# A gated linear attention layer on eight cores: the attention's output made with channels in front, its mean squares by a product with ones, a square root on ScalarE and a reciprocal on VectorE

## The chip, the cores and the metric

One Trainium2 chip, all 8 cores, one launch. Each core takes one of the 8 sequences of the batch (4096 tokens of 1024 channels); nothing passes between cores. The metric is the time of the slowest core in microseconds (us). Engines: TensorE (PE, with its weight loads as PEld), VectorE (DVE), ScalarE (ACT), GpSimd (POOL), SyncE (SP, which only issues DMAs).

## The reference

Per sequence, with B = 8, S = 4096, D = 1024, 4 heads, keys 128 and values 256 wide per head, chunked in the reference by 64:

```python
h = rmsnorm(x, g_norm) * (1.0 + scale[:, None]) + shift[:, None]
z = h @ w_in
(pv, pg, q, k, v, gg, a_low, mg_pool, mg_gla) = jnp.split(z, SPLIT_POINTS, axis=-1)
pooled = causal_multiscale_pool(pv)
mixed = jnp.einsum('bsgc,gcd->bsgd', pooled, w_pool_group).reshape(B, S, POOL_WIDTH)
y_pool = mixed * pool_scale * jax.nn.silu(pg)
log_a = jax.nn.log_sigmoid((a_low @ w_alpha_up + b_alpha)) / GLA_GATE_NORMALIZER
o = gla_chunked(q, k, v, log_a)          # (B, S, heads, 256)
o = rmsnorm(o, g_gla_head).reshape(B, S, GLA_VAL_DIM)
y_gla = o * jax.nn.silu(gg)
merged = (jax.nn.sigmoid(mg_pool) * (y_pool @ w_pool_out)
          + jax.nn.sigmoid(mg_gla) * (y_gla @ w_gla_out))
out = merged @ w_out
return x + gate[:, None] * out           # then rmsnorm with g_final
```

What the change touches is the one line `o = rmsnorm(o, g_gla_head)`, a norm over the 256 values of each head, and how o reaches the product with w_gla_out.

## The kernel before, in words

The sequence is worked in 4 phases (`NP`) of 1024 tokens, in two halves `a` of 512. All matrices are bf16, all sums in PSUM are fp32. `all_stages` (L121) writes one list of stages, keys (stage, phase, index), and each engine walks the same list in order and does its part of each stage; semaphores, counted per stage, tie the engines together. An engine never leaves its order. So where a stage stands in the list sets what waits behind it on every engine.

Each phase has a front (`front`: the decay gates al, up, ln and scan; v, then q and k), a middle (`middle`, L66) and a back (`back`: wgo, the merge, wo, and the next phase's transposed x). The middle has 96 dense groups, each one product of eight 128x512 matmuls (`product`, L371): groups 0 to 15 are gg (Silu by ScalarE), 16 to 47 pv and pg (pv copied and pg through Silu by ScalarE; pooled by VectorE at stage win, a scan and a scalar_tensor_tensor, L741 and L743; multiplied by GpSimd at stage yp, L888; histories copied by GpSimd, L869 to L881), 48 to 63 mgp (Sigmoid, L588), 64 to 79 wpo (evicted by VectorE, L756), 80 to 95 mgg (Sigmoid, L593). In phase 0 a fold stage stands beside each gg group, and two ga products.

Between them stand the 8 attention chunks of 128 tokens. Chunk c starts at group b = 8 + 11c: kt (4 transposes of k, L476) and sc (4 score products, L482; masked by VectorE, L761) at b; o (L492 and L494), d (L500) and st at b + 2; nrm at b + 5; ot at b + 8. The stage o writes `pO`, PSUM banks 4 and 5, tokens in the partitions, 4 heads of 256 columns. In st ScalarE squares each head with an accumulator read (L606), GpSimd makes 1/sqrt(mean + eps) by a multiply-add and a pow (L893, L895); VectorE updates the state (L770) and ScalarE copies it to bf16 (L613). In nrm VectorE scales each head by it and by the broadcast gain (L778) into `on`. In ot TensorE transposes `on` in 8 pieces (L506) and VectorE multiplies them out of PSUM onto `sgg`, which holds Silu(gg) with channels in front (L784). The next phase's x comes in beside all this: stage xs squares it on ScalarE (L519), at groups 54, 59 and so on; xm scales it on VectorE (L658), at 56, 61 and so on.

PSUM banks are given out by `plan_banks` (L148): o has 4 and 5, d has 6 and 7, and from the first gg to the first wgo everything else takes banks 0 to 3, the one used longest ago; a TensorE stage waits until the bank's last user was evicted (`taken`). The wgo products of half a wait for the eviction of the last ot of that half (L461). Weights come in blocks of 1 MB through 5 slots, cast by GpSimd's DMA queue; x of the next phase is loaded by SyncE after the last yp of the phase, since it takes the pooling's place in `rw`.

```python
at.setdefault(b, []).extend([("sc", p, c)] if last else [("kt", p, c), ("sc", p, c)])
at.setdefault(b + 2, []).extend([("o", p, c), ("st", p, c)] if last else [("o", p, c), ("d", p, c), ("st", p, c)])
at.setdefault(b + 5, []).append(("nrm", p, c))
at.setdefault(b + 8, []).append(("ot", p, c))
```

Of the kernel before, what the change touches and what calls it, by code (L numbers as in the profile page):

```python
# [177 lines left out]
def build_nc():  # L178
# [7 lines left out]
    cols_d = din("cols", [128, 36])  # L186
# [3 lines left out]
    gh_d = din("g_gla_head", [256])  # L190
# [31 lines left out]
    with ExitStack() as es:  # L222
# [3 lines left out]
        def view(t, b0, shape, dt):  # L226
# [20 lines left out]
        gh_bc = sb("gh_bc", [128, 256], F32)  # L247
        cols = sb("cols_sb", [128, 36], F32)
# [53 lines left out]
        rows = [yo[m % NYO][:, :] if m < 8 * NP - 5 else view(r_w, 4096 * (m - 8 * NP + 5), (D,), F32) for m in range(8 * NP)]  # L302
        ps_bc, bg_bc = yo[0], yo[2]
# [6 lines left out]
                 "h_in", "h_out", "l_out", "wsum", "fix", "psw", "pl", "yp", "v_act", "g_up", "s_bf", "sq", "var", "rs", "on",  # L310
# [56 lines left out]
        def _(pe):  # L367
# [8 lines left out]
            for key in order:  # L376
# [82 lines left out]
                elif st == "wgo":  # L459
                    a, j = divmod(i, 8)  # L460
                    pe.wait_ge(S["ot_sb"], 8 * p + 4 * a + 4)  # L461
# [167 lines left out]
        def _(dve):  # L629
# [22 lines left out]
            for key in order:  # L652
# [51 lines left out]
                elif st == "fold":  # L704
                    b, k = divmod(i, 8)
                    if i == 0:
                        dve.wait_ge(S["bc_in"], 64)
# [6 lines left out]
                elif st == "ga":  # L714
                    dve.wait_ge(S["ga_ps"], n)
                    dve.wait_ge(S["bc_in"], 64)
# [55 lines left out]
                elif st == "nrm":  # L772
                    dve.wait_ge(S["rs"], n)
                    dve.wait_ge(S["sq"], n)
                    dve.wait_ge(S["bc_in"], 64)
                    for h in range(4):
                        hs = slice(h * 256, (h + 1) * 256)
                        m = dve.scalar_tensor_tensor(out=on[i % 2][:, hs], in0=pO[:, hs], scalar=rsq[:, i % 2, h:h + 1], in1=gh_bc[:, :], op0=ALU.mult, op1=ALU.mult)  # L778
                    m.then_inc(S["on"], 1)
# [38 lines left out]
        def _(pool):  # L818
            tz, to, tif, ttf = (pool_f[:, 128 * q:128 * (q + 1)] for q in range(4))
            pool.memset(tz, 0.0).then_inc(S["pool_set"], 1)  # L820
            pool.memset(to, 1.0).then_inc(S["pool_set"], 1)

# [222 lines left out]
```

## Time and profile before

| | |
|---|---|
| three timed runs | 1437.06 us median, 1265.6 to 1521.77 us |
| the profiled execution | 1265.0 us; span 1263.0 us on the slowest core (1260.7 to 1263.0 over the cores) |
| granted clock, mean of a core | 0.992 to 0.999 |
| TensorE / VectorE / ScalarE / GpSimd busy | 97% / 48% / 39% / 27% of the span |

The span runs from a core's first instruction to its last; the execution's own time has a little around it (2 us here). A matmul's record is longer than the step from one to the next, because they overlap; the step is read from start times. A few matmul records are missing from the trace, so a count of 15 or 47 stands for 16 or 48. "L373" is line 373 of the kernel before. A releaser in brackets is what ended the idle time before an instruction.

### The profile page before, as it was taken

How to read it: one execution, taken by the hardware profiler on the slowest of the kernel's cores; microseconds unless marked ns; L12 is line 12 of the kernel's file. 1: busy time of each engine (PE TensorE's matmuls, PEld its weight loads, DVE VectorE, ACT ScalarE, POOL GpSimd, SP SyncE). 2: the span in 40 equal slices, each digit the busy share in tenths (PEclk: the TensorE clock that was granted, in tenths of full speed). 3: DMA queues.
4: the chain of work that ended last, by engine and by line, in shares of the span. 5: the costliest groups of instructions: out<-in, count | busy, mean ns of one | idle time of the engine just before them, and what ended most of it. 6: DMA issues, size and time to landing. Idle time of an engine off the chain costs nothing.

```text
span 1262.7 us, 22056 instructions; the slowest of 8 cores (1260.7 to 1263.0 us)
## 1 busy us (share of the span) xinstructions
PE 1221.8 (97%) x6564; PEld 598.1 (47%) x6564; DVE 612.3 (48%) x1000; ACT 491.5 (39%) x1051; POOL 346.9 (27%) x529
## 2 busy tenths in 40 slices
PE   2799999999999999999999999999999999999997
PEld 2345554454444455454444454545444444545443
DVE  5453565446573246353556326544357423635236
ACT  3063445342154445544035344453315444442302
POOL 5000344114420045221432015521341103531043
PEclk9999999999999999999999999999999999999999
DMA  9996923896479424762268634364227931383103
GB/s 209 169 184 104 179 35 68 155 192 143 98 175 222 85 36 67 133 150 86 37 165 176 191 68 68 61 158 117 68 63 187 212 91 34 68 179 73 67 1 133
DMA packets 28751, 148.56 MB, mean 118 GB/s; under 512 B 3360, under 2 KB 3616, under 8 KB 17632
## 3 DMA queue, kind: packets, MB, share of 16 engines
q0 software_dynamic: 11376, 78.12, 38.5%
q1 hardware_dynamic: 17264, 69.04, 16.4%
q8 instruction: 60, 0.98, 0.3%
q14 instruction: 51, 0.42, 0.1%
HBM read 204.29 MB, written 20.97 MB: 178 GB/s over the span
## 4 chain that ended last, share of the span: by engine, by line
PE 93%; DMA 4%; DVE 1%; issue 1%; POOL 0%; ACT 0%; SPq 0%; DVEq 0%; POOLq 0%; ACTq 0%
PE ps L373 68%; PE ps L470 8%; PE ps L429 8%; DMA yp<-w_ada 1%; PE ps L506 1%; PE ps L492 1%; PE ps L494 1%; PE ps L500 1%; DMA rw<-x 1%; DMA rqk<-x 1%; PE ps L398 1%; PE ps L384 1%; PE ps L447 1%; PE ps L482 1%; PE ps L422 1%
## 5 line engine op out<-in xcount | busy, mean ns | idle before, releaser
L373 PE MATMUL ps<-hT,slot 128*128 128x512 bf16 x2944 | 652.7, 379 | 2.2 <-ACT t L588 1.6
L373 PEld LDWEIGHTS ps<-hT,slot 128*128 128x128 bf16 x2944 | 285.5, 98 | 330.2 <-issue 3.5
L824 POOL DMA_DIRECT2D slot<-w_blocks x70 | 41.6, 596 | 403.9 <-PE ps L373 284.5
L470 PE MATMUL ps<-slot,t 128*128 128x512 bf16 x512 | 119.5, 379 | 0.0
L373 PE MATMUL ps<-sgg,slot 128*128 128x512 bf16 x512 | 117.0, 379 | 0.0
L373 PE MATMUL ps<-yp,slot 128*128 128x512 bf16 x512 | 113.9, 379 | 0.0
L429 PE MATMUL ps<-slot,hT 128*128 128x512 bf16 x456 | 104.9, 379 | 0.0
L900 POOL TENSOR_TENSOR t<-t,tmp 128x512 bf16<-128x512 bf16 x64 | 76.0, 1188 | 90.6 <-DVE tmp L791 90.6
L626 ACT ACTIVATE junkf<-yo 128x1024 bf16<-128x1024 f32 x27 | 28.4, 1052 | 146.2 <-DVE yo L803 146.2
L703 DVE TENSOR_TENSOR rqk<-ps,rw 128x512 bf16<-128x512 f32 x64 | 44.2, 691 | 82.6 <-PE ps L373 56.2
L770 DVE SCALAR_TENSOR_TENSOR G_f<-G_f,decay,ps 128x256 f32<-128x256 f32 x124 | 51.3, 475 | 57.0 <-PE ps L500 57.0
L470 PEld LDWEIGHTS ps<-slot,t 128*128 128x128 bf16 x512 | 50.0, 98 | 59.7
L791 DVE TENSOR_TENSOR tmp<-ps,yp 128x512 f32<-128x512 f32 x64 | 44.2, 691 | 68.1 <-PE ps L373 62.2
L373 PEld LDWEIGHTS ps<-yp,slot 128*128 128x128 bf16 x512 | 49.8, 98 | 56.8
L888 POOL TENSOR_TENSOR yp<-rw 128x512 bf16<-128x512 f32 x64 | 73.5, 1164 | 10.8 <-ACT rw L579 10.4
L761 DVE TENSOR_TENSOR scs<-ps,trimask 128x512 bf16<-128x512 f32 x32 | 22.0, 689 | 111.3 <-PE ps L482 111.3
L373 PEld LDWEIGHTS ps<-sgg,slot 128*128 128x128 bf16 x512 | 49.2, 98 | 55.5
L429 PEld LDWEIGHTS ps<-slot,hT 128*128 128x128 bf16 x456 | 44.0, 98 | 55.3 <-issue 3.4
L756 DVE TENSOR_TENSOR t<-ps,t 128x512 bf16<-128x512 f32 x64 | 44.1, 690 | 48.0 <-PE ps L373 48.0
L593 ACT ACTIVATE yp<-ps 128x512 bf16<-128x512 f32 x64 | 37.8, 594 | 73.5 <-PE ps L373 73.2
L613 ACT ACTIVATE S_bf<-G_f,decay 128x256 bf16<-128x256 f32 x124 | 52.8, 496 | 29.2 <-DVE G_f L770 29.2
L579 ACT ACTIVATE rw<-ps 128x512 bf16<-128x512 f32 x64 | 38.1, 595 | 57.1 <-PE ps L373 50.5
(129 smaller groups left out, 1308.9 us busy)
## 6 DMA issues: line engine op xcount, KB each, us to landing
slot<-w_blocks POOLq DMA_DIRECT2D x70, 1024.0 KB, 12.0
rw<-x SPq DMA_DIRECT2D x29, 512.0 KB, 9.1
yo<-x SPq DMA_DIRECT2D x27, 512.0 KB, 6.5
y<-yo SPq DMA_DIRECT2D x27, 512.0 KB, 5.0
slot<-wscr SPq DMA_DIRECT2D x12, 1024.0 KB, 5.3
rv<-x SPq DMA_DIRECT2D x4, 512.0 KB, 8.3
rqk<-x SPq DMA_DIRECT2D x4, 512.0 KB, 12.2
sgg<-w_ada POOLq DMA_DIRECT2D x4, 512.0 KB, 15.5
```

Of the source, the lines that this page charges most:

```text
L373: m = pe.matmul(bk(key), lhsT=slot[:, k, j * 128:(j + 1) * 128], rhs=rhs3[:, k, :], start=(k == 0), stop=(k == 7))
L429: m = pe.matmul(bk(key), lhsT=hT[s // 4][:, k, (s % 4) * 128:(s % 4 + 1) * 128], rhs=sl[:, k, :], start=(k == 0), stop=(k == 7))
L470: m = pe.matmul(bk(key), lhsT=t1[s // 4][:, k, (s % 4) * 128:(s % 4 + 1) * 128], rhs=sl[:, k, :], start=(k == 0), stop=(k == 7))
L579: act.activation(out=spg[i % 4], in_=bk(key), func=AF.Silu).then_inc(S["pg_sb"], 1)
L613: m = act.activation(out=S_bf[:, h, :], in_=G_f[:, h, :], func=AF.Copy, scale=decay[:, p % 2, h, i:i + 1])
L703: dve.tensor_tensor(out=(qd if st == "q" else kinv)[:, i, :], in0=bk(key), in1=edge[m % 4], op=ALU.mult).then_inc(S[st + "_sb"], 1)
L756: dve.tensor_tensor(out=t1[a][:, j, :], in0=bk(key), in1=t1[a][:, j, :], op=ALU.mult).then_inc(S["wpo_sb"], 1)
L770: m = dve.scalar_tensor_tensor(out=G_f[:, h, :], in0=G_f[:, h, :], scalar=decay[:, pp % 2, h, pi:pi + 1], in1=pD[:, h * 256:(h + 1) * 256] ...
L791: dve.tensor_tensor(out=tmp[q % 3][:, :], in0=bk(key), in1=ypool[a][:, j, :], op=ALU.mult).then_inc(S["wgo_sb"], 1)
L824: pool.dma_start(out=slots[num[(p, b)] % NSLOT][:, :, :].rearrange("p k n -> p (k n)"), in_=wb_d[WROW[b]]).then_inc(slot_in["cast", num[(p ...
L888: pool.tensor_tensor(out=ypool[a][:, j, :], in0=pl[i % 3], in1=spg[i % 4], op=ALU.mult).then_inc(S["yp"], 1)
L900: pool.tensor_tensor(out=t1[a][:, j, :], in0=t1[a][:, j, :], in1=tmp[tmp_no[key] % 3][:, :], op=ALU.add).then_inc(S["mrg"], 1)
```

## The change

The stage o swaps its operands: v (or the state) becomes the stationary operand, in halves of 128 channels, and the scores (or q) the moving one, so that `pO` holds channels in the partitions and tokens in the columns. One ScalarE instruction squares all of it; GpSimd adds the two halves of each head; at b + 5 the stage ot is now one product of a 128x128 matrix of ones with these sums, which gives each token's sum of squares in every partition; ScalarE takes sqrt(sum/256 + eps) out of PSUM into `tmp[1]`. At b + 8, in nrm, VectorE takes the reciprocal in place, scales the two halves by it and by the gain (now two columns of `cols`), and multiplies the result onto `sgg`. There are no transposes of o, no pow, and no broadcast of the gain. `on` serves as the two scratch tiles, `tmp[1]` and `tmp[2]` are borrowed between wgo stages.

```diff
@@ middle
-        at.setdefault(b + 5, []).append(("nrm", p, c))
-        at.setdefault(b + 8, []).append(("ot", p, c))
+        at.setdefault(b + 5, []).append(("ot", p, c))
+        at.setdefault(b + 8, []).append(("nrm", p, c))
@@ tiles
+        ones = sb("ones", [128, 128], BF16)
...
+        osq, ysc = (on[q][:, :].rearrange("p (h e t) -> p h e t", h=4, e=2) for q in range(2))
+        osum = tmp[2][:, 0:256].bitcast(BF16).rearrange("p (h t) -> p h t", h=4)
+        root = tmp[1][:, :].rearrange("p (h t) -> p h t", h=4)
@@ TensorE
                 elif st == "wgo":
-                    pe.wait_ge(S["ot_sb"], 8 * p + 4 * a + 4)
+                    pe.wait_ge(S["yg"], 8 * p + 4 * a + 4)
...
                     for h in range(4):
-                        hs = slice(h * 256, (h + 1) * 256)
-                        m = pe.matmul(pO[:, hs], lhsT=scs[i % 2][:, h, :], rhs=vtok[:, i, hs], start=True, stop=(n == 1))
-                        if n > 1:
-                            m = pe.matmul(pO[:, hs], lhsT=qd[:, 4 * (i // 4) + h, c4], rhs=S_bf[:, h, :], start=False, stop=True)
+                        for e in range(2):
+                            ob = slice(h * 256 + e * 128, h * 256 + (e + 1) * 128)
+                            m = pe.matmul(pO[:, ob], lhsT=vtok[:, i, ob], rhs=scs[i % 2][:, h, :], start=True, stop=(n == 1))
+                            if n > 1:
+                                m = pe.matmul(pO[:, ob], lhsT=S_bf[:, h, e * 128:(e + 1) * 128], rhs=qd[:, 4 * (i // 4) + h, c4], start=False, stop=True)
...
                 elif st == "ot":
-                    pe.wait_ge(S["on"], n)
-                    for k in range(8):
-                        m = pe.transpose(out=pT[:, k, :], in_=on[i % 2][:, k * 128:(k + 1) * 128], identity=ident[:, :])
-                    m.then_inc(S["ot_ps"], 1)
+                    pe.wait_ge(S["osum"], n)
+                    pe.matmul(bk(key), lhsT=ones[:, :], rhs=osum.rearrange("p h t -> p (h t)"), start=True, stop=True).then_inc(S["ot_ps"], 1)
@@ ScalarE
+                elif st == "ot":
+                    act.wait_ge(S["ot_ps"], n)
+                    act.wait_ge(S["wal_sb"], 1)
+                    if n > 1:
+                        act.wait_ge(S["on"], n - 1)
+                    if i == 0 and p:
+                        act.wait_ge(S["mrg"], 16 * p)
+                    act.activation(out=tmp[1][:, :], in_=bk(key), func=AF.Sqrt, scale=1.0 / 256, bias=EPS).then_inc(S["ot_sb"], 1)
...
                 elif st == "st":
                     act.wait_ge(S["o_ps"], n)
-                    for h in range(4):
-                        hs = slice(h * 256, (h + 1) * 256)
-                        m = act.activation(out=on[i % 2][:, hs], in_=pO[:, hs], func=AF.Square, accum_out=ssq[:, i % 2, h:h + 1])
-                    m.then_inc(S["sq"], 1)
+                    if n > 1:
+                        act.wait_ge(S["osum"], n - 1)
+                    act.activation(out=on[0][:, :], in_=pO, func=AF.Square).then_inc(S["sq"], 1)
@@ VectorE
                 elif st == "nrm":
+                    a = i // 4
+                    dve.wait_ge(S["ot_sb"], n)
+                    if n > 1:
+                        dve.wait_ge(S["yg"], n - 1)
+                    dve.reciprocal(out=tmp[1][:, :], in_=tmp[1][:, :]).then_inc(S["rs"], 1)
                     dve.wait_ge(S["rs"], n)
-                    for h in range(4):
-                        hs = slice(h * 256, (h + 1) * 256)
-                        m = dve.scalar_tensor_tensor(out=on[i % 2][:, hs], in0=pO[:, hs], scalar=rsq[:, i % 2, h:h + 1], in1=gh_bc[:, :], op0=ALU.mult, op1=ALU.mult)
+                    for e in range(2):
+                        m = dve.scalar_tensor_tensor(out=ysc[:, :, e, :], in0=pO.rearrange("p (h e t) -> p h e t", h=4, e=2)[:, :, e, :], scalar=cols[:, 36 + e:37 + e],
+                                                     in1=root, op0=ALU.mult, op1=ALU.mult)
                     m.then_inc(S["on"], 1)
-                elif st == "ot":
-                    a = i // 4
-                    dve.wait_ge(S["ot_ps"], n)
+                    dve.wait_ge(S["on"], n)
                     dve.wait_ge(S["gg_sb"], 16 * p + 16)
-                    dve.tensor_tensor(out=sgg[a][:, :, c4], in0=bk(key).bitcast(BF16).rearrange("p (k t) -> p k t", t=128), in1=sgg[a][:, :, c4], op=ALU.mult).then_inc(S["ot_sb"], 1)
+                    dve.tensor_tensor(out=sgg[a][:, :, c4], in0=on[1][:, :].rearrange("p (k t) -> p k t", t=128), in1=sgg[a][:, :, c4], op=ALU.mult).then_inc(S["yg"], 1)
@@ GpSimd
                 elif st == "st":
                     pool.wait_ge(S["sq"], n)
-                    pool.tensor_scalar(out=rsq[:, i % 2, :], in0=ssq[:, i % 2, :], scalar1=1.0 / 256, scalar2=EPS, op0=ALU.mult, op1=ALU.add).then_inc(S["var"], 1)
-                    pool.wait_ge(S["var"], n)
-                    pool.tensor_tensor(out=rsq[:, i % 2, :], in0=rsq[:, i % 2, :], in1=mhalf[:, 0:4], op=ALU.pow).then_inc(S["rs"], 1)
+                    if n > 1:
+                        pool.wait_ge(S["ot_ps"], n - 1)
+                    pool.tensor_tensor(out=osum, in0=osq[:, :, 0, :], in1=osq[:, :, 1, :], op=ALU.add).then_inc(S["osum"], 1)
```

Besides, VectorE's first wgo eviction of a phase waits for the last norm of the phase, a memset of `ones` stands in GpSimd's head, and `cols` is two columns wider.

## Rows read from the trace of the kernel before

**Rows 1.** The page: busy time by engine, and the chain that ended last.

```profile
PE 1221.8 (97%) x6564; PEld 598.1 (47%) x6564; DVE 612.3 (48%) x1000; ACT 491.5 (39%) x1051; POOL 346.9 (27%) x529
...
PE 93%; DMA 4%; DVE 1%; issue 1%; POOL 0%; ACT 0%; SPq 0%; DVEq 0%; POOLq 0%; ACTq 0%
```

**Rows 2.** Waits of TensorE: who waited for whom, us in total, times, longest.

```profile
PE ps L373 <- ACT t L588: 1.3, 1, 1.3
```

**Rows 3.** Groups by line and shape, PE: xcount, busy us, mean ns, idle before.

```profile
L506 PE MATMUL ps<-ident,on 128*128 128x128 bf16 x256 | 19.5, 219 | 0.0
```

**Rows 4.** Timeline, PE: start us, length us, line, operation, out<-in, xcount.

```profile
471.75 0.39 PE L482 MATMUL ps<-rqk 128*128 128x128 bf16 x4
471.98 3.62 PE L373 MATMUL ps<-hT,slot 128*128 128x512 bf16 x16
...
517.82 0.27 PE L492 MATMUL ps<-rv,scs 128*128 128x256 bf16 x1
517.93 0.27 PE L494 MATMUL ps<-S_bf,rqk 128*128 128x256 bf16 x1
```

**Rows 5.** Groups by line and shape, ScalarE.

```profile
L606 ACT ACTIVATE on<-ps 128x256 bf16<-128x256 f32 x128 | 47.3, 384 | 25.8 <-PE ps L494 25.5 <-PE ps L492 0.3
...
L588 ACT ACTIVATE t<-ps 128x512 bf16<-128x512 f32 x64 | 37.4, 595 | 49.1 <-PE ps L373 48.8
...
L519 ACT ACTIVATE rw<-rw 128x1024 bf16<-128x1024 f32 x24 | 25.2, 1048 | 5.8 <-DMA rw<-x 5.8
...
L588 ACT ACT_TABLE_LOAD x4 | 5.1, 1283 | 4.5 <-PE ps L373 4.5
```

**Rows 6.** Groups by line and shape, VectorE.

```profile
L778 DVE SCALAR_TENSOR_TENSOR on<-ps,rsq,gh_bc 128x256 bf16<-128x256 f32 x128 | 52.9, 476 | 14.9 <-POOL rsq L895 14.8
...
L743 DVE SCALAR_TENSOR_TENSOR rw<-rw 128x512 f32<-128x512 f32 x50 | 34.6, 693 | 5.5
...
L741 DVE TENSOR_TENSOR_SCAN rw<-rw,lsum 128x512 f32<-128x512 f32 x26 | 33.3, 1282 | 37.3 <-POOL rw L869 29.6 <-POOL rw L873 6.1 <-ACT rw L574 1.7
...
L784 DVE TENSOR_TENSOR sgg<-ps,sgg 128x1024 bf16<-128x1024 bf16 x32 | 22.0, 688 | 61.2 <-PE ps L506 42.1 <-ACT sgg L564 19.1
```

**Rows 7.** Groups by line and shape, GpSimd.

```profile
L900 POOL TENSOR_TENSOR t<-t,tmp 128x512 bf16<-128x512 bf16 x64 | 76.0, 1187 | 90.6 <-DVE tmp L791 90.6
...
L895 POOL TENSOR_TENSOR rsq<-rsq,mhalf 128x4 f32<-128x4 f32 x32 | 37.3, 1166 | 5.0 <-POOL rsq L893 0.4
...
L893 POOL TENSOR_SCALAR rsq<-ssq 128x4 f32<-128x4 f32 x32 | 6.7, 209 | 139.7 <-ACT on L606 139.3
```

**Rows 8.** Timeline of the pv/pg stage of phase 1, VectorE, PE, GpSimd.

```profile
463.84 1.28 DVE L741 TENSOR_TENSOR_SCAN rw<-rw,lsum 128x512 f32<-128x512 f32 x1 [1.33 <-POOL rw L869]
465.23 0.69 DVE L743 SCALAR_TENSOR_TENSOR rw<-rw 128x512 f32<-128x512 f32 x1
...
468.69 0.69 DVE L743 SCALAR_TENSOR_TENSOR rw<-rw 128x512 f32<-128x512 f32 x1
...
476.96 10.31 PE L373 MATMUL ps<-hT,slot 128*128 128x512 bf16 x47
...
477.46 2.27 POOL L888 TENSOR_TENSOR yp<-rw 128x512 bf16<-128x512 f32 x2
479.82 0.19 POOL L893 TENSOR_SCALAR rsq<-ssq 128x4 f32<-128x4 f32 x1
```

**Rows 9.** Timeline of the wpo stage of phase 1, VectorE and PE.

```profile
552.50 0.69 DVE L756 TENSOR_TENSOR t<-ps,t 128x512 bf16<-128x512 f32 x1 [1.04 <-PE ps L373]
...
553.70 0.74 DVE L658 TENSOR_SCALAR rw<-rw,xrs 128x1024 bf16<-128x1024 f32 x1
...
558.01 0.39 PE L482 MATMUL ps<-rqk 128*128 128x128 bf16 x4
```

**Rows 10.** Timeline, PE, behind two waits (in brackets: idle before, releaser).

```profile
25.07 3.57 PE L398 MATMUL ps<-ident,rw 128*128 128x128 bf16 x32 [4.03 <-DVE rw L658]
...
527.51 3.61 PE L373 MATMUL ps<-hT,slot 128*128 128x512 bf16 x16 [1.31 <-ACT t L588]
```

More of the change, by code:

```diff
@@ L185, in build_nc @@
     x_d = din("x", [NTOK, D])
-    cols_d = din("cols", [128, 36])
+    cols_d = din("cols", [128, 38])
     bgate_d = din("b_gate", [D])
@@ L189, in build_nc @@
     ps_d = din("pool_scale", [D])
-    gh_d = din("g_gla_head", [256])
     wa_d = din("w_ada", [8, 128, 2048])
@@ L246, in build_nc @@
         gfin_bc = sb("gfin_bc", [128, D], F32)
-        gh_bc = sb("gh_bc", [128, 256], F32)
-        cols = sb("cols_sb", [128, 36], F32)
+        ones = sb("ones", [128, 128], BF16)
+        cols = sb("cols_sb", [128, 38], F32)
         sc_bf = sb("sc_bf", [128, 8], BF16)
@@ L309, in build_nc @@
                  "x_sq", "x_var", "x_rs", "x_xn", "adac", "mod", "ln", "scan", "dec", "edge",
-                 "h_in", "h_out", "l_out", "wsum", "fix", "psw", "pl", "yp", "v_act", "g_up", "s_bf", "sq", "var", "rs", "on",
+                 "h_in", "h_out", "l_out", "wsum", "fix", "psw", "pl", "yp", "v_act", "g_up", "s_bf", "sq", "osum", "rs", "on", "yg",
                  "mrg", "wog", "f_sq", "f_var", "f_rs", "f_y"]
@@ L706, in _ @@
                     if i == 0:
-                        dve.wait_ge(S["bc_in"], 64)
+                        dve.wait_ge(S["bc_in"], 48)
                         for g in range(4):
@@ L715, in _ @@
                     dve.wait_ge(S["ga_ps"], n)
-                    dve.wait_ge(S["bc_in"], 64)
+                    dve.wait_ge(S["bc_in"], 48)
                     dve.tensor_tensor(out=gate_bc[:, i * 512:(i + 1) * 512], in0=bk(key), in1=bg_bc[:, i * 512:(i + 1) * 512], op=ALU.add).then_inc(S["ga_sb"], 1)
@@ L789, in _ @@
                     dve.wait_ge(S["mgg_sb"], 16 * p + 2 * j + a + 1)
+                    if i == 0:
+                        dve.wait_ge(S["yg"], 8 * p + 8)
+                        dve.wait_ge(S["ot_ps"], 8 * p + 8)
                     tmp_free(dve, key)
@@ L821, in _ @@
             pool.memset(to, 1.0).then_inc(S["pool_set"], 1)
+            pool.memset(ones[:, :], 1.0)
             def cast(p, b):
@@ L890, in _ @@
                     pool.wait_ge(S["sq"], n)
-                    if n > 2:
-                        pool.wait_ge(S["on"], n - 2)
-                    pool.tensor_scalar(out=rsq[:, i % 2, :], in0=ssq[:, i % 2, :], scalar1=1.0 / 256, scalar2=EPS, op0=ALU.mult, op1=ALU.add).then_inc(S["var"], 1)
-                    pool.wait_ge(S["var"], n)
-                    pool.tensor_tensor(out=rsq[:, i % 2, :], in0=rsq[:, i % 2, :], in1=mhalf[:, 0:4], op=ALU.pow).then_inc(S["rs"], 1)
+                    pool.wait_ge(S["wup_sb"], 1)
+                    if n > 1:
+                        pool.wait_ge(S["ot_ps"], n - 1)
+                    if i == 0 and p:
+                        pool.wait_ge(S["mrg"], 16 * p)
+                    pool.tensor_tensor(out=osum, in0=osq[:, :, 0, :], in1=osq[:, :, 1, :], op=ALU.add).then_inc(S["osum"], 1)
                 elif st == "wgo":
@@ L1023, in make_in_maps @@
     shared = dict(
-        b_gate=f(b_ada[2048:3072]), g_final=f(inputs["g_final"]), pool_scale=f(inputs["pool_scale"][0]), g_gla_head=f(inputs["g_gla_head"][0]),
+        b_gate=f(b_ada[2048:3072]), g_final=f(inputs["g_final"]), pool_scale=f(inputs["pool_scale"][0]),
         w_ada=f(w_ada[:, 0:2048].reshape(8, 128, 2, 8, 128).transpose(3, 1, 2, 0, 4).reshape(8, 128, 2048)),
@@ L1028, in make_in_maps @@
         w_al=f(w_in[:, 5120:5136].reshape(8, 128, 16).transpose(1, 0, 2).reshape(128, 128)), w_alpha_up=f(inputs["w_alpha_up"][0]))
-    rest = [col(v) for v in (b_ada[0:1024], b_ada[1024:2048], f(inputs["g_norm"][0]), f(inputs["b_alpha"][0]))]
+    rest = [col(v) for v in (b_ada[0:1024], b_ada[1024:2048], f(inputs["g_norm"][0]), f(inputs["b_alpha"][0]), f(inputs["g_gla_head"][0]))]
     maps = []
```

9 lines of the change are left out of this document (removed).

## The prediction

> **What bounds the kernel now.** I read the page first. TensorE is busy 97% of the span and the chain that ended last is 93% TensorE [rows 1]; VectorE stands at 48%, ScalarE at 39%, GpSimd at 27%. So a change pays by TensorE work taken away and costs by waits put before a TensorE instruction; time on another engine costs nothing until its cover is used up. Next the waits of TensorE: behind the head, where it waits for x and the weights, the longest is 1.3 us on one ScalarE eviction [rows 2]. There is no slack that a new stall could use: each microsecond of it is a microsecond of span.
>
> The unit below is one of the 32 chunks (4 phases of 8). A chunk is spread over 11 groups of eight 128x512 matmuls; eight take 1.73 us (216 ns each: the 16 that start at 471.98 end after 3.62 us, the last record being about 0.38 us long [rows 4]). Groups of a phase's middle are numbered 0 to 95: 0 to 15 are gg, 16 to 47 pv and pg, 48 to 63 mgp, 64 to 79 wpo, 80 to 95 mgg. In these stages the products have only PSUM banks 0 to 3, taken in turn, also by kt, sc and ot; so an eviction may come about three groups late (5.2 us), and two where kt and sc or ot take banks in between.
>
> **TensorE's own work.** Per chunk the change removes 8 transposes (256 records [rows 3]), and turns 8 o matmuls of 256 columns into 16 of 128 columns. From one o matmul to the next it takes 110 ns (517.82 to 517.93), for the four 128x128 products of sc 0.23 us, 56 ns each, although each has its own weights [rows 4]. So o goes from 8 x 109 = 0.87 us to 16 x 55.5 = 0.89 us. ot goes from 8 x 55.5 = 0.44 us to one 512-column matmul of 0.216 us. Net -0.21 us a chunk, times 32 is -6.7 us. This lies on the path and is the whole gain. From the other side: if the weight load set the pace for 128 columns, o would cost more (a rival below).
>
> **ScalarE.** Four squares of 384 ns [rows 5], each with its accumulator read, go by at about 0.36 us apiece, 1.45 us in all; one square of 1024 elements is 1.05 us by the row of the x squares: -0.4 us. New is Sqrt over 512 elements from PSUM, 0.6 us like the sigmoid evictions of that size (595 ns), and a table load of 1283 ns [rows 5] ahead of it and another when the next Silu or Sigmoid comes, since today there are only 4 loads at that line, one a phase. That is at most 32 x 2 x 1.28 = 82 us, ScalarE from 39% to about 46%. Beside other work: Sqrt runs at group 5 after the chunk's start, and the next eviction comes at most 2.6 + 0.6 us late, against the 5.2 us that three banks give. I take nothing for it. Without that cover it costs what exceeds the banks. The Trainium skill's page "ScalarE: Activation LUTs", section "Rules for kernel authors", budgets about 2.7 us for each switch of set; the row's load is 1.28 us. By the page's figure the two switches are an estimated 5.4 us and the chunk would stall some tenths of a us, by the row it doesn't.
>
> **GpSimd.** It gives up a multiply-add (209 ns) and a pow (1166 ns) on 128x4, and takes one add of 128x512, 1.19 us by its like [rows 7]. Even. But TensorE now waits for it: the ones product stands at group 5, three groups (5.2 us) after o, where the transposes stood at group 8. Square 1.05 and add 1.19 fit into 5.2 us wherever GpSimd is free; it is not free in pv/pg.
>
> **VectorE.** Before: four scaled copies at group 5 (476 ns each [rows 6], 1.65 us as they overlap) and a 0.69 us product at group 8. After, all at group 8 in one block: reciprocal, two scalar_tensor_tensor of 128x512 (693 ns each [rows 6]), one product of 1024 bf16 (688 ns from PSUM [rows 6]; up to 1.3 us if two SBUF operands go element by element), and two waits on itself of 0.1 us. The block is R + 2.2 us.
>
> No row shows a reciprocal. Lower end: one pass of a 128x512 instruction, 0.69 us. Upper end, by the only function here that is not an add or multiply: GpSimd's pow against its multiply-add on the same 128x4 tile, 1166 to 209 ns, is 5.6 times; with some 0.1 us of fixed time taken off both it is 9.7 times [rows 7]. Times 0.69 us this gives 3.9 and 6.7 us. 
>
> (a) pv/pg, chunks 1 and 2. Phase 1, on the clock of the old trace: the pooling pair at 463.8 ends at 465.9 [rows 8]; with Sqrt 0.4 us behind, the block runs 466.4 to 472.5. The next pooling pair (1.28 + 0.69, 2.0 us [rows 6]) ends at 474.5, not 469.4. GpSimd's two yp products take 2.3 us and its copy of the next history 0.2: 476.9 (it can't do the latter earlier, it stands behind). Two more pairs: 480.9; the two yp products: 483.2; only then, in GpSimd's order, chunk 2's add: 484.5. TensorE has done its three groups after o at 481.9 (476.96 less one lost record, plus 5.2 [rows 8]): stall 2.6 us. The kernel before shows how thin it is already: the yp products at 477.46 hold the norm's GpSimd work of this chunk back to 479.82 [rows 8]. Then VectorE runs without a pause (state update, two pairs, block, two pairs) and gives chunk 3's scores at 499.5, wanted at 499.2: 0.3 us. 2.9 us a phase, 11.6 us; in phase 0 the block of chunk 0 begins after the last fold and holds sc back by another 1.0 us: 12.6 us.
>
> (b) wpo, chunk 5. VectorE evicts every group here. Group 70's eviction starts at 552.50 [rows 9] and ends at 553.1; block to 559.2; the x scaling behind it 0.74; group 71's eviction ends at 560.6. TensorE wants that bank for sc at 558.0 [rows 9]: 2.6 us; the next bank is 0.4 us late as well: 3.0 us. Phase 3 has no x scaling (2.3), in phase 0 a ga product in between takes about 0.8 off (2.2): 3.0 + 3.0 + 2.3 + 2.2 = 10.5 us. It is hidden up to a block of 3.5 us, R = 1.3.
>
> **One gain beside it.** The stall of 1.3 us in phase 1 [rows 2, 10] comes from ScalarE waiting for x, which is loaded when the pooling ends. There the old scaled copies stood ahead of the last two pairs; now they stand behind: x comes earlier, -1.3 us. The removed broadcast, the two more columns of cols and the memset of ones lie in the head beside DMA: 0.
>
> **Sum.** The profiled execution took 1265.0 us (span 1263.0). -6.7 - 1.3 + 12.6 + 10.5 = +15: 1280 us. The median of the three runs shown, 1437.06, is far above it, the lowest, 1265.6, agrees with it; I forecast against the latter.
>
> **Rivals.** A: the reciprocal is one pass, R = 0.69. Both stalls vanish (block 2.9 us, under 3.5), and -6.7 is left, with or without the 1.3: 1258 us. For it: every VectorE instruction of 512 elements in the profile is 0.4 to 1.3 us. Against: none is a division. B (slower): the stalls cost more than their length since TensorE's clock falls in them. The first matmuls after the 4.03 us wait at 25.07 run 32 in 3.57 us, 107 ns each, the pace of 1.2 GHz, where later ones need 56; after the 1.31 us wait at 527.51 sixteen take 3.61 us, the 2.4 GHz pace [rows 10]. My stalls are 2.6 to 3.0 us, between the two. It decides from there on: each of 8 such stalls then loses what that burst did, half of 3.57 us, 14 us in all: 1294. The same side is reached by R = 6.7: 8 blocks x 2.8 = +22: 1302. C: 128-column o matmuls go at the 98 ns of a weight load: +0.7 us x 32 = +22: 1302; against it sc's 56 ns. D: ScalarE's loads fill the banks, 1 us in each of 32 chunks: 1312; against it the 5.2 us cover. E: the change does less than it says, since stalls in front of GpSimd's add eat the saved transposes but VectorE hides: within 5 us of 1265; part of A's side.
>
> **How the numbers follow.** Forecast 0.5 (own range 1272 to 1290), A and E 0.18, B with large R 0.24, C 0.04, D 0.04. The bound that a measurement of this kernel can tell is 2%, 1240 and 1290 us. Slower by more than that: B, C, D at most of their weight and a little of the forecast's top, 0.32. Faster by more than 25 us would need four times the TensorE work removed: 0.02. Within: 0.66. The range goes from A to R = 6.7, 1256 to 1304.
>
> **What would show it.** Right: RECIPROCAL x32 at 3.5 to 4.5 us; ACT_TABLE_LOAD some 60 more, 1283 ns each; o records at 56 ns pitch; TensorE waits in phases 1 to 3 of 2 to 3 us on GpSimd's add at the ones product of chunk 2 and on VectorE's wpo eviction at chunk 5's successor; VectorE near 58%. Wrong: a reciprocal under 1.3 us or over 5, TensorE waits for ScalarE in gg or mgp, a granted clock below 1 behind a stall, or an o pitch near 98 ns.

## The result and the profile after

| | time, median | spans of the cores |
|---|---|---|
| before, beside it | 1267.42 us | 1260.7 to 1263.0 us in the profiled execution |
| changed | 1308.18 us | 1298.9 to 1304.3 us |

The ratio of changed to before is 1.0336, 95% interval 1.0324 to 1.0348: slower by 41 us by the medians (42 by the ratio), where +15 us was forecast with a range up to 1304. (Some executions of both kernels were disturbed and stand as high as 1522 us; the ratio leaves them out.)

The page of the changed kernel, busy time and the chain that ended last:

```profile
PE 1229.1 (94%) x6592; PEld 591.8 (45%) x6592; DVE 716.1 (55%) x968; ACT 560.5 (43%) x915; POOL 346.3 (27%) x498
...
PE 84%; DVE 8%; issue 3%; DMA 3%; ACT 1%; POOL 0%; DVEq 0%; SPq 0%; POOLq 0%; ACTq 0%
```

Against [rows 1] TensorE fell from 97% of the span to 94%, and of the chain from 93% to 84%; VectorE, which had 1% of the chain, has 8%. VectorE is at 55% of the span, not near its bound by the average. Who TensorE waited for (us in total, times, longest), the head's entries left out:

```profile
PE ps L506 <- POOL tmp L904: 12.3, 4, 3.4
PE ps L374 <- ACT rw L586: 7.9, 4, 2.7
PE ps L483 <- DVE t L759: 7.2, 3, 2.6
...
PE ps L494 <- DVE scs L764: 3.9, 4, 1.2
...
PE ps L374 <- DVE t L759: 1.3, 3, 0.5
...
PE ps L477 <- DVE t L759: 1.1, 1, 1.1
PE ps L374 <- ACT t L595: 0.8, 1, 0.8
```

34.5 us, where [rows 2] shows 1.3 and the one other wait of the middle was 0.5. What the new instructions cost:

```profile
L780 DVE RECIPROCAL tmp<-tmp 128x512 f32<-128x512 f32 x32 | 107.1, 3348 | 43.9 <-ACT tmp L526 43.9
...
L783 DVE SCALAR_TENSOR_TENSOR on<-ps,cols_sb,tmp 128x512 bf16<-128x512 f32 x64 | 45.1, 746 | 3.4
...
L526 ACT ACT_TABLE_LOAD x28 | 35.9, 1283 | 7.8 <-PE ps L506 7.3
```

The reciprocal of 128x512 takes 3.35 us, the scaled products 746 ns (the 693 of [rows 6] was assumed), and line 526 alone has 28 table loads of 1283 ns; there are 69 in all, 13 before.

How TensorE's own part came out is seen best from chunk to chunk. The table gives, for phase 1, the time from the start of one chunk's sc products to the start of the next, from the PE timeline, less the same time before (21.2 us for most, 22.66 for 4 to 5, 152.1 for the last). It also has the experiments, told below.

| phase 1, us against before | 0 to 1 | 1 to 2 | 2 to 3 | 3 to 4 | 4 to 5 | 5 to 6 | 6 to 7 | 7 to the next phase |
|---|---|---|---|---|---|---|---|---|
| changed | -0.21 | -0.21 | +4.65 | +1.97 | -0.75 | +2.57 | +1.95 | -0.20 |
| recip_none | -0.21 | -0.20 | -0.19 | -0.17 | +2.33 | -0.21 | -0.21 | -0.21 |
| recip_half | -0.21 | -0.20 | +1.68 | +1.64 | +2.20 | +0.97 | +0.26 | -0.20 |
| recip_twice | -0.21 | -0.20 | +6.64 | +6.51 | +1.02 | +6.02 | +2.79 | +1.48 |
| recip_free | -0.21 | -0.20 | -0.19 | +0.20 | +2.46 | -0.21 | -0.22 | -0.20 |
| recip_busy | -0.21 | -0.20 | +4.69 | +1.49 | +0.45 | +2.57 | +1.50 | -0.20 |
| add_first | -0.21 | -0.20 | +3.20 | +3.41 | +0.62 | +2.57 | +2.10 | -0.20 |
| ones_late | -0.21 | -0.21 | +2.61 | +3.69 | -0.63 | +2.57 | +2.99 | +0.93 |
| ones_b6 | -0.21 | -0.21 | +1.47 | +4.40 | -1.03 | +2.57 | +1.94 | -0.20 |
| ln_exp_b6 | -0.21 | -0.21 | -0.21 | -0.22 | -0.59 | -0.22 | -0.21 | -0.20 |

Wherever nothing waits, a chunk is 0.21 us shorter, as worked out. The sixteen o products of a chunk run from first to last start in 0.83 us, 55 ns each:

```profile
512.28 0.22 PE L494 MATMUL ps<-scs,rv 128*128 128x128 bf16 x1
...
513.11 0.22 PE L496 MATMUL ps<-rqk,S_bf 128*128 128x128 bf16 x1
```

All that phase 1 lost stands between chunks 2 and 4 and between 5 and 7 (4 to 5 has the old wait for x, 1.3 us, in what it is compared with). Phases 2 and 3 repeat it: +3.56 and +2.98, +3.55 and +3.02 for the pv/pg places, +2.58 and +1.68, +1.90 and +2.13 for the wpo one. Phase 0 loses more in pv/pg, +5.97 and +3.86, and +0.93 from chunk 1 to 2, and less in wpo, +1.44 and +0.27.

**The add.** VectorE, GpSimd and TensorE around chunk 2 of phase 1, to hold against [rows 8]:

```profile
477.34 3.35 DVE L780 RECIPROCAL tmp<-tmp 128x512 f32<-128x512 f32 x1
...
484.38 0.69 DVE L746 SCALAR_TENSOR_TENSOR rw<-rw 128x512 f32<-128x512 f32 x1
...
491.51 0.69 DVE L746 SCALAR_TENSOR_TENSOR rw<-rw 128x512 f32<-128x512 f32 x1
...
492.21 2.26 POOL L896 TENSOR_TENSOR yp<-rw 128x512 bf16<-128x512 f32 x2
494.44 1.14 POOL L904 TENSOR_TENSOR tmp<-on 128x512 bf16<-128x512 bf16 x1
...
487.52 5.34 PE L374 MATMUL ps<-hT,slot 128*128 128x512 bf16 x24
495.73 0.47 PE L506 MATMUL ps<-tmp,ones 128*128 128x512 bf16 x1 [2.86 <-POOL tmp L904]
```

The reciprocal starts at 477.34, the next pooling pair ends at 485.1, the two after it at 492.2; then GpSimd's two yp products and only then its add, 494.44 to 495.6. TensorE's three groups were done at 492.9 and the ones product starts at 495.73, having waited 2.86 us. These are the links of the prediction's chain to the add, in its order.

**The bank.** What the prediction didn't have stands 25 us later, at group 46:

```profile
511.22 2.26 POOL L896 TENSOR_TENSOR yp<-rw 128x512 bf16<-128x512 f32 x2
...
513.93 1.28 DVE L744 TENSOR_TENSOR_SCAN rw<-rw,lsum 128x512 f32<-128x512 f32 x1 [2.12 <-POOL rw L877]
...
516.63 1.64 DVE L773 SCALAR_TENSOR_TENSOR G_f<-G_f,decay,ps 128x256 f32<-128x256 f32 x4
...
518.43 1.71 ACT L616 ACTIVATE S_bf<-G_f,decay 128x256 bf16<-128x256 f32 x4 [3.92 <-DVE G_f L773]
520.04 0.57 ACT L586 ACTIVATE rw<-ps 128x512 bf16<-128x512 f32 x1
...
520.95 3.40 PE L374 MATMUL ps<-hT,slot 128*128 128x512 bf16 x15 [1.78 <-ACT rw L586]
```

VectorE's state update (line 773) comes behind two pooling instructions and ends at 518.3; the first of these, at 513.93, has itself waited 2.12 us for GpSimd's copy of the pooling's history (line 877), which stands behind GpSimd's two yp products of 511.22. So in pv/pg VectorE isn't late by its own work alone: pooling, yp product, history copy and next pooling make a loop through both engines, and the block stands inside it. ScalarE, in order, has stood in front of it and can only then make S_bf (line 616, 518.43 to 520.1) and the evictions that are queued behind (line 586 at 520.04). TensorE wants the bank of the first of these, of group 43, waits 1.78 us and goes on at 520.95. ScalarE's waits for the state update went from 29.1 us in all in the old kernel to 69.6 us here. The ones product has a part in it: standing at group 5 it takes one of the four banks, so that the group behind it needs a bank whose eviction is queued after S_bf. In phase 0 that part is nearly the whole: the kernel before makes S_bf just as late there (198.46 us) and TensorE waited 0.52 us; here it waits 2.71, and 2.34 in the kernel without the reciprocal (recip_none below). In phases 1 to 3, where the wait is 1.70 to 1.78, it takes both, since recip_none has none there.

**The wpo bank,** against [rows 9]:

```profile
569.97 3.34 DVE L780 RECIPROCAL tmp<-tmp 128x512 f32<-128x512 f32 x1
573.42 1.41 DVE L783 SCALAR_TENSOR_TENSOR on<-ps,cols_sb,tmp 128x512 bf16<-128x512 f32 x2
...
576.27 1.88 DVE L759 TENSOR_TENSOR t<-ps,t 128x512 bf16<-128x512 f32 x3
...
577.21 0.38 PE L483 MATMUL ps<-rqk 128*128 128x128 bf16 x4 [2.62 <-DVE t L759]
578.07 5.15 PE L374 MATMUL ps<-yp,slot 128*128 128x512 bf16 x16 [0.47 <-DVE t L759]
```

The block holds the evictions of line 759 back until 576.27, and sc waits 2.62 us, the next group 0.47.

**The clock.** Those 16 matmuls at 578.07 take 5.15 us; after the shorter wait of [rows 10] sixteen took 3.61. The same place in windows (us; busy and count of PE, PEld, DVE, ACT, POOL; granted clock; DMA share; GB/s):

```profile
576.00:580.00 4.00, 2.32 (x9) 0.98 (x10) 2.75 (x5) 0.37 (x2) 0.74 (x2) 0.72 0.88 195
580.00:584.00 4.00, 4.00 (x29) 2.19 (x28) 1.30 (x2) 0.00 (x0) 0.00 (x0) 0.85 0.18 72
```

The granted clock averages 0.72 and 0.85 in the two stretches, where it was 1.00 all through the middle before: a piece at 1.2 GHz. But not every long wait has one behind it. On this core the clock fell at six waits, of 1.96 to 3.43 us, and not at two others as long, of 2.84 us and of 3.20:

```profile
1118.52 0.38 PE L506 MATMUL ps<-tmp,ones 128*128 128x512 bf16 x1 [3.20 <-POOL tmp L904]
1119.14 10.52 PE L374 MATMUL ps<-hT,slot 128*128 128x512 bf16 x48 [0.24 <-ACT rw L581]
```

Those 48 go at full pace, 10.52 us; the 48 behind the wait of 2.86 us at 495.73 took 11.96. Over the eight cores a piece at 1.2 GHz follows 37 of the 60 waits of 2.26 us and more, 6 of the ten of 1.78 to 1.96, and none of the 39 of 1.08 to 1.74. Each core spends 17 to 27 us of the middle at 1.2 GHz, none before. Half of it is lost, 9 to 14 us. The core means say the same, 0.982 to 0.991 against 0.992 to 0.999.

**The account** for core 7: waits +34 (34.5 and 0.9 in smaller groups, less the old 1.8), low clock +10, TensorE's own work -7, together +37 of 41 us. Of the other 4 us, 0.9 are TensorE's waits that end in nothing that the profile shows; the rest I did not split.

### The profile page after: what moved, and what is told of

Same layout as the page of the kernel before. It is cut to its first block, busy times and chain, and to the rows that moved or that the text cites. A ratio compares the mean times of both kernels' runs of the same rounds, so it can differ in the third digit from the quotient of the medians.

```text
span 1304.3 us, 21992 instructions; the slowest of 8 cores (1298.9 to 1304.3 us)
## 1 busy us (share of the span) xinstructions
PE 1229.1 (94%) x6592; PEld 591.8 (45%) x6592; DVE 716.1 (55%) x968; ACT 560.5 (43%) x915; POOL 346.3 (27%) x498
## 4 chain that ended last, share of the span: by engine, by line
PE 84%; DVE 8%; issue 3%; DMA 3%; ACT 1%; POOL 0%; DVEq 0%; SPq 0%; POOLq 0%; ACTq 0%
PE ps L374 61%; PE ps L471 8%; PE ps L430 8%; DVE rw L744 2%; DVE tmp L780 2%; DMA yp<-w_ada 1%; DMA rqk<-x 1%; PE ps L494 1%; DVE rw L746 1%; PE ps L496 1%; DVE on L783 1%; PE ps L502 1%; PE ps L399 1%; PE ps L385 1%; PE ps L448 1%
## 5 line engine op out<-in xcount | busy, mean ns | idle before, releaser
L780 DVE RECIPROCAL tmp<-tmp 128x512 f32<-128x512 f32 x32 | 107.1, 3348 | 43.9 <-ACT tmp L526 43.9
L374 PE MATMUL ps<-yp,slot 128*128 128x512 bf16 x512 | 119.2, 390 | 1.6 <-DVE t L759 1.3
L616 ACT ACTIVATE S_bf<-G_f,decay 128x256 bf16<-128x256 f32 x124 | 52.8, 496 | 69.6 <-DVE G_f L773 69.6
L904 POOL TENSOR_TENSOR tmp<-on 128x512 bf16<-128x512 bf16 x32 | 37.7, 1178 | 138.9 <-ACT on L610 138.8
L810 DVE TENSOR_TENSOR yo<-ps,yo 128x512 f32<-128x512 f32 x54 | 37.3, 691 | 48.1 <-PE ps L471 43.3
```

Of the source, the lines that this page charges most:

```text
L374: m = pe.matmul(bk(key), lhsT=slot[:, k, j * 128:(j + 1) * 128], rhs=rhs3[:, k, :], start=(k == 0), stop=(k == 7))
L616: m = act.activation(out=S_bf[:, h, :], in_=G_f[:, h, :], func=AF.Copy, scale=decay[:, p % 2, h, i:i + 1])
L780: dve.reciprocal(out=tmp[1][:, :], in_=tmp[1][:, :]).then_inc(S["rs"], 1)
```

## The experiments

Three theories. V: VectorE's block of some 6 us at group 8 holds back what stands behind it in VectorE's order. S: ScalarE's 56 added table loads hold the banks. T: the ones product at group 5 asks for GpSimd's add too early. All times are medians; ratios are to the kernel before on the same chip, with their 95% interval.

### recip_none, recip_half, recip_twice: the length of the block

```diff
 # recip_none
-                    dve.reciprocal(out=tmp[1][:, :], in_=tmp[1][:, :]).then_inc(S["rs"], 1)
-                    dve.wait_ge(S["rs"], n)
 # recip_half
-                    dve.reciprocal(out=tmp[1][:, :], in_=tmp[1][:, :]).then_inc(S["rs"], 1)
+                    dve.reciprocal(out=tmp[1][:, 0:256], in_=tmp[1][:, 0:256]).then_inc(S["rs"], 1)
 # recip_twice
-                    dve.wait_ge(S["rs"], n)
+                    dve.wait_ge(S["rs"], 2 * n - 1)
+                    dve.reciprocal(out=tmp[1][:, :], in_=tmp[1][:, :]).then_inc(S["rs"], 1)
+                    dve.wait_ge(S["rs"], 2 * n)
```

> The reciprocal is left out, so the output is scaled by the root instead of its inverse. Theory V (VectorE's 6 us block at group 8 holds back the poolings, the mask, the state update and the wpo evictions): the block falls from 5.8 to 2.3 us, under the 3.5 us that the wpo stage hides, all four kinds of TensorE waits go, and what is left is the -0.21 us a chunk: 1256 to 1262 us. Theory S (ScalarE's 60 added table loads fill the PSUM banks): the loads are all still here, 1295 us or more. Theory T (the ones product simply comes too early for GpSimd's add): waits of about 3 us on the add remain, 1285 us or more.

> The reciprocal runs over the first two heads only (the other two are scaled by the root), R about 1.7 instead of 3.35 us. Theory V: the block is 4.0 us, half a microsecond over what wpo hides; waits of at most 1 us each, no stretch at the 1.2 GHz clock behind them: 1260 to 1272 us. If the loss went only with the length of the block, and the clock had no part, it would be at the middle between the kernel without the reciprocal and the changed one, about 1283 us.

> The reciprocal is taken twice, so the output is scaled by the root. The block grows by 3.45 us. Theory V: each of the three waits a phase behind it (the add in pv/pg, the bank behind the late state update, the bank in wpo) grows by about that: 12 x 3.45 = 41 us and more stretches at the low clock, 1345 to 1370 us. Theory S or T: under 1315 us.

| | reciprocal, us per chunk | time, us | ratio | us at 1.2 GHz per core |
|---|---|---|---|---|
| recip_none | 0 | 1265.47 | 1.0004 (0.9993 to 1.0015) | 0 to 7 |
| recip_half | 1.75 | 1283.94 | 1.0148 (1.0130 to 1.0166) | 0 to 10 |
| changed | 3.35 | 1308.18 | 1.0336 (1.0324 to 1.0348) | 17 to 27 |
| recip_twice | 6.7 | 1366.79 | 1.0811 (1.0794 to 1.0829) | 68 to 75 |

Without the reciprocal all of the slowdown is gone, with all the table loads and the early ones product still there: S and T fall as main causes. But it is not under the kernel before, as V had it (1256 to 1262): a miss by 3 us, and the 6.7 us of TensorE's work are eaten by something else. TensorE's waits in recip_none:

```profile
PE ps L374 <- ACT rw L586: 2.3, 1, 2.3
PE ps L374 <- ACT t L595: 2.2, 1, 2.2
```

Two waits of 2.3 and 2.2 us on ScalarE's evictions, once each, and on this core low clock behind both. The first, at 200.87, is the bank of group 5 without any reciprocal: S_bf starts at 198.43, as in the kernel before, and only the bank is another. (Theory B below.)

The half was a miss: 1260 to 1272 was expected, 1284 came. TensorE's waits in recip_half:

```profile
PE ps L506 <- POOL tmp L904: 6.8, 4, 2.3
PE ps L374 <- ACT rw L586: 5.9, 3, 2.7
...
PE ps L483 <- DVE t L759: 2.4, 3, 1.0
```

The wpo wait is as worked out, 2.4 us in three places at a block of 4 us. But in pv/pg half a reciprocal already costs 1.7 us twice a phase (the table): there is no slack for VectorE in pv/pg at all, the 3.5 us cover holds for wpo only. The doubled reciprocal came in the range, 1366.79 us, but by its mechanism only for wpo. Three waits were to grow, and two of them shrank, the one on the add from 12.3 to 5.0 us and the one on the bank from 7.9 to 0.5; what grew in their place is the wait for the masked scores, from 3.9 to 44.1:

```profile
PE ps L494 <- DVE scs L764: 44.1, 13, 5.7
...
PE ps L483 <- DVE t L759: 17.6, 3, 6.1
PE ps L506 <- POOL tmp L906: 5.0, 4, 1.6
```

From 0 to 6.7 us the loss per us of reciprocal rises: 10.4, 15 and 18 us (differences of the ratios times 1264.5, over those of the reciprocal). The stretches at 1.2 GHz rise with it; half of their means (2, 6, 21 and 71 us) taken off, it is about 9, 10 and 10.5, nearly a straight line. The rise is the clock's.

### no_table: the table loads

```diff
-                    act.activation(out=tmp[1][:, :], in_=bk(key), func=AF.Sqrt, scale=1.0 / 256, bias=EPS).then_inc(S["ot_sb"], 1)
+                    act.activation(out=tmp[1][:, :], in_=bk(key), func=AF.Copy, scale=1.0 / 256).then_inc(S["ot_sb"], 1)
```

> The square root is left out: ScalarE scales the sums by 1/256 with a plain copy, so that no table has to be switched, and the reciprocal is of the mean square. Theory V: within 5 us of the changed kernel, 1300 to 1308 us, since the loads lie beside TensorE's three other banks. Theory S: most of the loss goes, under 1280 us.

1305.78 us, 1.0322 (1.0303 to 1.0340). Its waits are those of the changed kernel:

```profile
PE ps L506 <- POOL tmp L904: 11.8, 4, 3.4
PE ps L374 <- ACT rw L586: 7.5, 4, 2.7
```

The intervals of the two overlap; 56 loads, 72 us of ScalarE, cost nothing that could be measured.

### recip_free, recip_busy: the place

```diff
-                    dve.reciprocal(out=tmp[1][:, :], in_=tmp[1][:, :]).then_inc(S["rs"], 1)
-                    dve.wait_ge(S["rs"], n)
+                    if i in [0, 3, 4, 6, 7]:          # recip_busy: [1, 2, 5]
+                        dve.reciprocal(out=tmp[1][:, :], in_=tmp[1][:, :]).then_inc(S["rs"], 1)
+                        dve.wait_ge(S["rs"], 5 * p + [0, 3, 4, 6, 7].index(i) + 1)
```

> The reciprocal is taken in chunks 0, 3, 4, 6 and 7 of each phase only; in chunks 1, 2 and 5 the output is scaled by the root. Theory P (place: a 3.35 us reciprocal is free where nothing of VectorE's stands in TensorE's way, in gg, mgp and mgg): 20 reciprocals, 67 us of VectorE time, cost nothing but the 1.1 us in phase 0 that its chunk 0 costs: 1264 to 1269 us, as without any. Rival (the loss goes with VectorE's busy time, wherever it is): five eighths of the loss, about 1290 us.

> The counterpart: the reciprocal is taken in chunks 1, 2 and 5 only, 12 in all. Theory P: the whole loss, 1300 to 1307 us. Rival: three eighths of it, about 1281 us.

recip_free: 1266.50 us, 1.0021 (1.0011 to 1.0031). recip_busy: 1305.57 us, 1.0325 (1.0309 to 1.0341). Twenty reciprocals cost about 2 us, the twelve in chunks 1, 2 and 5 cost all of it. Both came as theory P had them. The waits of recip_free are those of recip_none and the 1.0 us on the mask in phase 0:

```profile
PE ps L374 <- ACT rw L586: 2.6, 2, 2.3
PE ps L374 <- ACT t L595: 2.4, 1, 2.4
...
PE ps L494 <- DVE scs L764: 1.0, 1, 1.0
```

### add_first, ones_late, ones_b6: the order in pv/pg

```diff
 # add_first: chunk 2's st ahead of group 31's two yp products
     out = []
+    dense[31], held = dense[31][:2], dense[31][2:]
+    at[32] = at[32] + held
 # ones_late (b + 7) and ones_b6 (b + 6)
-        at.setdefault(b + 5, []).append(("ot", p, c))
+        at.setdefault(b + 7, []).append(("ot", p, c))
```

> The changed kernel with the reciprocal; only chunk 2 differs: GpSimd's add stands ahead of the two yp products of group 31 instead of behind them. Theory V: the wait of about 3 us a phase on the add shrinks by the 2.3 us of the two products, and the low clock behind it goes: 1290 to 1298 us. Rival (VectorE is so far behind that the time comes back at the next mask or state update): 1300 to 1307 us.

> The changed kernel with the reciprocal; the ones product stands at group 7 instead of 5. The waits on the add and on ScalarE's bank at group 46 go (12 and 8 us and half of the low clock), but VectorE waits about a microsecond for the root with everything behind it: theory V says the mask and wpo waits grow by that, 1285 to 1300 us. Theory T says that all but the wpo waits go, under 1280 us.

> The changed kernel, reciprocal and all, with the ones product one group later, at group 6, as in the fastest kernel so far. If the two edits of that kernel act apart, this one gains the same 9 us: about 1296 us. If VectorE's chain bounds pv/pg as theory V has it, the place of the product moves the wait to another of its users and nothing is gained: 1303 to 1310 us.

add_first: 1305.59 us, 1.0327 (1.0312 to 1.0342), nothing gained; the rival was right. Its TensorE in phase 1, where the changed kernel has one wait of 2.86 us:

```profile
493.30 0.38 PE L508 MATMUL ps<-tmp,ones 128*128 128x512 bf16 x1 [0.64 <-POOL tmp L906]
496.14 10.52 PE L376 MATMUL ps<-hT,slot 128*128 128x512 bf16 x48 [2.46 <-ACT rw L583]
...
512.08 0.22 PE L496 MATMUL ps<-scs,rv 128*128 128x128 bf16 x1 [1.52 <-DVE scs L766]
```

The wait on the add is down to 0.64 us, as planned, and right behind it TensorE waits 2.46 us for a bank, since ScalarE still stands before the late state update, then 1.52 us for the mask. ones_late: 1312.27 us, 1.0377 (1.0358 to 1.0397), outside both ranges, slower than the changed kernel. No wait on the add is left, and the mask has taken it over:

```profile
PE ps L494 <- DVE scs L764: 17.2, 9, 3.8
PE ps L374 <- ACT rw L581: 8.2, 4, 2.3
```

ones_b6: 1300.87 us, 1.0290 (1.0272 to 1.0308): some 6 us gained where 9 or none were expected, so neither reading holds alone. Its waits:

```profile
PE ps L494 <- DVE scs L764: 11.4, 6, 2.8
...
PE ps L506 <- ACT rw L581: 6.8, 4, 2.3
```

Three orders, three sets of names, and 1301 to 1312 us. The wait in a profile names the last link; most of its length comes from further back, from the loop of VectorE and GpSimd with the block in it. That the block's length drives it is shown by recip_none to recip_twice. Whether GpSimd's part would do as well, the history copy taken ahead of the yp products, was not tried.

### ln_exp, ln_exp_b6: without the reciprocal, all computed

```diff
-                    act.activation(out=tmp[1][:, :], in_=bk(key), func=AF.Sqrt, scale=1.0 / 256, bias=EPS).then_inc(S["ot_sb"], 1)
+                    act.activation(out=tmp[1][:, :], in_=bk(key), func=AF.Ln, scale=1.0 / 256, bias=EPS).then_inc(S["rs"], 1)
+                    act.wait_ge(S["rs"], n)
+                    act.activation(out=tmp[1][:, :], in_=tmp[1][:, :], func=AF.Exp, scale=-0.5).then_inc(S["ot_sb"], 1)
...
-                    dve.reciprocal(out=tmp[1][:, :], in_=tmp[1][:, :]).then_inc(S["rs"], 1)
-                    dve.wait_ge(S["rs"], n)
 # ln_exp_b6 besides
-        at.setdefault(b + 5, []).append(("ot", p, c))
+        at.setdefault(b + 6, []).append(("ot", p, c))
```

> ScalarE makes exp(-ln(mean + eps)/2) instead of the root, in two passes of one table set, and VectorE has no reciprocal; all of the computation is there. Theory V: like the kernel without the reciprocal, 1262 to 1268 us, ScalarE's 0.6 us more per chunk being hidden. Theory S (ScalarE's time counts): 10 us or more above it.

> As ln_exp, with the ones product one group later, at group 6 of the chunk. Theory B (what was left without the reciprocal is the bank that the ones product takes at group 5: it pushes the next group onto the bank whose eviction stands behind ScalarE's wait for the state update): the waits of 2.3 us in phase 0 and 2.2 us in a mgp stage go, and the low clock behind them, 1256 to 1261 us, under the kernel before. Rival (the rest is 128-column products or a wait elsewhere): within 1.5 us of ln_exp.

ln_exp: 1268.77 us, 1.0030 (1.0018 to 1.0042), just above V's range and a little above recip_none. ln_exp_b6: 1259.25 us, 0.9957 (0.9944 to 0.9970), in the range of theory B, and 0.4% under the kernel before. Its page and what is left of TensorE's waits in the middle:

```profile
PE 1215.8 (97%) x6592; PEld 590.5 (47%) x6592; DVE 613.6 (49%) x936; ACT 580.6 (46%) x947; POOL 345.4 (27%) x498
```

```profile
PE ps L506 <- ACT rw L588: 0.8, 1, 0.8
...
PE ps L494 <- DVE scs L766: 0.6, 1, 0.6
PE ps L374 <- ACT sgg L573: 0.6, 1, 0.6
```

Both long waits on ScalarE's banks are gone by one group's shift, no core has a stretch at 1.2 GHz in the middle, and in phase 1 every chunk is at -0.2 us (4 to 5 includes part of the old wait for x). ScalarE is at 46%, VectorE at 49%. So the layout with channels in front is worth 5 us, about what its matmuls save; the root and reciprocal cost 39 us against this way to the inverse root with the ones product at group 5 (1.0336 against 1.0030), and 42 with it at group 6 (1.0290 against 0.9957).

## Why the prediction was wrong

- **TensorE's work, -6.7 us: right.** -0.21 us a chunk in every undisturbed interval; the o products go at 55 ns each, rival C is out.
- **ScalarE, 0: right** for the table loads (no_table). The Trainium skill's page "ScalarE: Activation LUTs", section "Rules for kernel authors", budgets 2.7 us for a switch. Here, in phase 1, an eviction ends at 472.58, the load takes 1283 ns from 472.59 and the root starts at 473.88, so the switch took 1.3 us, and the measurement decides. Rival D is out. But the bank that the ones product takes at group 5 is a cost of its own on the same banks: moving it one group was worth the difference of ln_exp and ln_exp_b6, 0.0073 of 1265, 9 us (with the reciprocal in the block, 6 us). The prediction counted bank slack from the ones product on, and not that ScalarE stands in front of the state update in just these three groups.
- **R = 3.9 us: 3.35 measured,** near, and by luck: nothing tied GpSimd's pow on a 128x4 tile to VectorE's division, and the same ratio with the fixed time taken off, the more careful one, gave 6.7. The page "VectorE: DVE Perf Modes" of the Trainium skill, section "First, the fixed hardware budget", has a repeat count of 8 for it; eight passes were an estimated 4.5 us. The half (1748 ns) and the whole (3348 ns) differ by 6.25 ns an element, 5.5 times the 1.14 ns of a scalar_tensor_tensor (1277 ns for 1024 elements, 693 for 512, before), so at that rate the trace shows fewer than eight passes.
- **(b) wpo, 10.5 us: 9.8 measured** (7.2 + 1.3 + 1.1 + 0.2), right in place and number, and in size for phases 1 to 3 (3.1, 2.6 and 2.5 us); phase 0 had 1.6 where 2.2 was forecast.
- **(a) pv/pg, 12.6 us: the step that failed, about half of what came.** The prediction had 12.6 us; 24.1 came, without the clock. The chain to the add was right (12.3 us in four waits, 2.84 to 3.43; 2.6 each was forecast). The mask was named, and cost 3.9 us where 2.2 was forecast. What I called "VectorE runs without a pause" I followed only to the mask, and it isn't so: VectorE stood 2.12 us at 487.79 and 2.70 at 496.47 for GpSimd's history copies. The state update in the same run is late as well, and ScalarE waits for it in front of its evictions: 7.9 us in four waits, priced at nothing. Some 2.3 of them, in phase 0, come from the ones product's bank without any reciprocal.
- **The clock: the second step that failed. The forecast kept 2.4 GHz behind its stalls, a term of nothing, and put the fall into rival B.** It belongs to the forecast's own stalls: 17 to 27 us at 1.2 GHz a core, 9 to 14 us lost. B had the right size, 14 us, but not the right rule, for it let the clock fall at every one of 8 stalls: 37 of 60 did it here, and the low stretches of a core cost 11 us in the mean. Forecast 1280, plus 8 for the bank and 10 for the clock, is 1298; the add and the mask were together 3.6 us above their terms, and what I did not split makes the rest.
- **The x load, -1.3 us: half.** The wait of 1.31 us is one of 0.77 now. Without the reciprocal it is 2.2 us, since the ones product takes a bank there as well: one group later, 2.1 us became 0.6 (ln_exp and ln_exp_b6).
- Of the signs named: VectorE 55% for 58%, the table loads, and the two waits in phases 1 to 3 were as said (1.96 to 3.20 us for 2 to 3); the granted clock below 1, named as a sign of a wrong prediction, is part of what made it so. TensorE's waits for ScalarE were named for gg or mgp; there only one came, of 0.77 us, and the four that cost stood in pv/pg.

## What to carry to other kernels

Before moving work into one block on an in-order engine, list everything that stands behind it until the next block and follow each one to the bottleneck, not only the first that arrives late; three fixes at or near the named wait moved it and gained 6 us at best, and a shorter block removed it. Work on an engine at half load was nearly free in five of eight places and cost 10 to 18 us, over the whole kernel, per us of reciprocal in the other three. And a stall of 2 to 3.5 us can cost more than its length: price it with a piece at half clock behind about three in five of them, as counted here.

## What the hardware showed that I had not expected

A VectorE reciprocal costs 6.25 ns per element and partition in fp32, where a scalar_tensor_tensor costs 1.14, and ScalarE's Ln and Exp in one table set do the inverse root of 128x512 in 1.2 us of its time, with the same number of table switches as the square root.

TensorE's clock can fall to 1.2 GHz behind a single wait of 2 to 3.4 us in the midst of dense work, and need not: in the changed kernel 48 matmuls took 11.96 us behind a wait of 2.86 us and 10.52, full pace, behind one of 3.20; in recip_none 12.21 behind one of 2.34. Behind waits up to 1.74 us no core of the changed kernel shows a fall. What decides between two waits of one length these runs don't show.
